# A two-layer encoder trunk on one core: seven instead of five pairs of the down projection as half-block products

### What is the reference?

```python
for l in range(DEPTH):                       # DEPTH = 2
    ...                                      # mixer, residual, RMSNorm -> h (512 x 1024)
    gu = jnp.einsum('bsd,df->bsf', h, w_gate_up[l])
    gate, up = gu[..., :FFN_HIDDEN], gu[..., FFN_HIDDEN:]
    y = jnp.einsum('bsf,fd->bsd', jax.nn.silu(gate) * up, w_down[l])
    x = x + rms_norm(y, post_ffn_g[l])
```

### Which lines change?

Seven pairs go through half-block products and eight tiles stay plain, where it was five and twelve. The chunks L10 and R10 are gone; L18 now stands between the fourth and the fifth pair, so no plain chunk stands between the P and the Q chunks. S2 and S4 are rounded in two portions (pairs 0 to 3, 4 to 6); S4 is written over A12, after the products that read A12. A Q chunk runs T1, T2, B22 in place of B22, T1, T2. The left rows 0 and 1 are squared and multiplied by the gain during the Q chunks, and the two accumulators of the last products are added up per bank before they go to the rows.

```diff
-    NP = 5
+    NP = 7
     K0_PLAIN = 2 * NP
-    DOWN = [("L", 10), ("P", 0), ("P", 1), ("L", 14), ("P", 2), ("P", 3), ("P", 4), ("L", 18),
-            ("Q", 0), ("Q", 1), ("Q", 2), ("Q", 3), ("Q", 4), ("R", 10), ("R", 14), ("R", 18)]
+    DOWN = [("L", 14)] + [("P", p) for p in range(4)] + [("L", 18)] + [("P", p) for p in range(4, NP)] + \
+        [("Q", p) for p in range(NP)] + [("R", 14), ("R", 18)]
...
+        H_HIGHS = [("S3", None), ("S1", None), ("S2", None), ("S4", EARLY), ("S4", LATE)]
+        H_LOWS = [("S3", None), ("S1", None), ("S2", EARLY), ("S4", EARLY), ("S2", LATE), ("S4", LATE)]
...
             def right_pair(l, p):
 
                 c = C_Q[p]
+                pe.wait_ge(pair_ready, pair_upto(l, c, Q_T1))
+                if p == 0:
+                    pe.wait_ge(h_ready, 6 * l + 4)
+                    pe.wait_ge(p7_added, 2 * (l + 1))
+                elif p == LATE[0]:
+                    pe.wait_ge(h_ready, 6 * (l + 1))
+                pair_product(l, c, Q_T1, "S1", 6, True, True)
+                pe.wait_ge(pair_ready, pair_upto(l, c, Q_T2))
+                if p < 2:
+                    pe.wait_ge(y_left_added, 4 * l + 2 * (p + 1))
+                pair_product(l, c, Q_T2, "S2", 0, True, True)
                 pe.wait_ge(pair_ready, pair_upto(l, c, Q_B22))
                 if p == 0:
-                    pe.wait_ge(h_ready, 4 * (l + 1))
                     pe.wait_ge(p1_kept, 2 * (l + 1))
                 pair_product(l, c, Q_B22, "S4", 4, True, False)
...
+                def s4_sums(pairs):
+
+                    s2, s4 = pairs_of(H_FULL["S2"], pairs), pairs_of(H_FULL["S4"], pairs)
+                    a12 = [pairs_of(t, pairs).bitcast(F32) for t in H_PARTS["A12"]]
+                    n = 6 * l + (2 if pairs == EARLY else 4)
+                    dve.wait_ge(w_done, upto(l, C_P[pairs[1] - 1], P_B21))
+                    dve.wait_ge(h_added, 6 * l + 2)
+                    tt(s4, a12[0], s2, ALU.subtract).then_inc(h_added, 1)
+                    dve.wait_ge(h_added, n + 1)
+                    tt(s4, s4, a12[1], ALU.add).then_inc(h_added, 1)
...
-                h_low("S3")
+                h_low(0)
                 for p in range(NP):
                     pair_sums(C_P[p])
                     pair_lows(C_P[p])
-                    if p < 4:
-                        h_sum(p)
-                for name in H_SUMS[1:]:
-                    h_low(name)
+                    if p < 2:
+                        s2_sum(p)
+                    elif p == 4:
+                        h_low(1)
+                    elif p == 5:
+                        s4_sums(EARLY)
+                        h_low(2)
+                h_low(3)
+                pair_sums(C_Q[0])
+                pair_lows(C_Q[0])
                 add_p7(0)
                 add_p7(1)
-                pair_sums(C_Q[0])
-                pair_lows(C_Q[0])
+                add_left(0)
+                add_left(1)
                 pair_sums(C_Q[1])
-                for r in range(ST):
-                    add_left(r)
+                add_left(2)
+                add_left(3)
                 pair_lows(C_Q[1])
+                s4_sums(LATE)
+                h_low(4)
                 for p in range(2, NP):
                     pair_sums(C_Q[p])
                     pair_lows(C_Q[p])
+                    if p == 2:
+                        h_low(5)
+                    elif p == 4:
+                        gain_a(2 * l + 1, range(2))
```

More of the change, by code:

```diff
@@ L50, in trunk @@
     C_P, C_Q = [[C_DOWN + DOWN.index((kind, p)) for p in range(NP)] for kind in "PQ"]
-    C_L_END, C_R0 = C_DOWN + DOWN.index(("L", 18)), C_DOWN + DOWN.index(("R", 10))
+    EARLY, LATE = (0, 4), (4, NP)
     P_B11, P_B21, P_T3, P_T4 = range(4)
-    Q_B22, Q_T1, Q_T2 = range(3)
+    Q_T1, Q_T2, Q_B22 = range(3)
     F0 = 2
@@ L197, in trunk, with pairs_of @@
                    "S1": (part_hi[:, NP:2 * NP, :], hid_hi[:, first_of_pair, right]),
-                   "S2": (part_hi[:, 2 * NP:3 * NP, :], part_lo[:, 0:NP, :]),
-                   "S4": (part_lo[:, NP:2 * NP, :], part_lo[:, 2 * NP:3 * NP, :])}
+                   "S2": (part_lo[:, 0:NP, :], part_lo[:, NP:2 * NP, :]),
+                   "S4": (hid_lo[:, second_of_pair, left], hid_hi[:, second_of_pair, left])}
         H_FULL = {"S3": hid_full[:, 1, first_of_pair, right], "S1": hid_full[:, 0, first_of_pair, right],
-                  "S2": part_full[:, 1, 0:NP, :], "S4": part_full[:, 1, 2 * NP:3 * NP, :]}
-        H_SUMS = ("S3", "S1", "S2", "S4")
+                  "S2": part_full[:, 1, NP:2 * NP, :], "S4": hid_full[:, 0, second_of_pair, left]}
+        H_HIGHS = [("S3", None), ("S1", None), ("S2", None), ("S4", EARLY), ("S4", LATE)]
+        H_LOWS = [("S3", None), ("S1", None), ("S2", EARLY), ("S4", EARLY), ("S2", LATE), ("S4", LATE)]
+        def pairs_of(t, pairs):
+            return t[:, slice(*pairs) if pairs else slice(0, NP), :]
+        p5 = part_full[:, 0, 2 * NP:2 * NP + 2, :], part_full[:, 1, 2 * NP:2 * NP + 2, :]
         def y_left_of(r):
-            return hid_full[:, r // 2, 4 + 2 * (r % 2):6 + 2 * (r % 2), left]
+            return hid_full[:, r % 2, 4:8:2, left] if r < 2 else hid_full[:, r % 2, 5:9:2, right]
         def in_two(t):
@@ L327, in trunk @@
         y_left_ready = sem("y_left_ready")
-        p5_added = sem("p5_added")
-        p6_added = sem("p6_added")
+        p5_kept = sem("p5_kept")
+        p56_added = sem("p56_added")
+        right_added = sem("right_added")
         y_b_added = sem("y_b_added")
@@ L442, in pair_raw @@
             kind, _ = DOWN[c - C_DOWN]
-            row, col = ((0, 0), (1, 0), (0, 1), (1, 1))[i] if kind == "P" else ((1, 1), (0, 1), (0, 0))[i]
+            row, col = ((0, 0), (1, 0), (0, 1), (1, 1))[i] if kind == "P" else ((0, 1), (0, 0), (1, 1))[i]
             return raw_half(l, c, col)[:, row * SE:(row + 1) * SE]
@@ L528, in load_half @@
                     elif kind_of(d) == "Q":
-                        sp.wait_ge(pair_ready, pair_upto(m, d, Q_T2))
+                        sp.wait_ge(pair_ready, pair_upto(m, d, Q_B22))
                     else:
@@ L592, in _ @@
                     load(l, c)
-                    r = c - C_P[2]
-                    if r == 0:
+                    if c == C_P[2]:
                         sp.wait_ge(w_done, upto(l, C_DOWN - 1, B22))
-                    if 0 <= r < ST:
-                        sp.dma_start(x_rows[:, r, :], x_spill[r * P:(r + 1) * P, :]).then_inc(x_back, 16)
-                    elif r == ST:
+                    for r, behind in enumerate((C_P[2], C_P[4], C_P[6], C_Q[0])):
+                        if c == behind:
+                            sp.dma_start(x_rows[:, r, :], x_spill[r * P:(r + 1) * P, :]).then_inc(x_back, 16)
+                    if c == C_Q[0]:
                         load_gain(gpost[:, :], post_ffn_g[l], gpost_landed)
@@ L912, in down_part @@
                 start = K0_PLAIN if kind == "L" or r >= 2 else None
-                last = wide_part(l, c, h, o, hid_left(r), range(k, k + 2), start, FT - 1)
+                last = wide_part(l, c, h, o, hid_left(r), range(k, k + 2), start,
+                                 FT - 1 if kind == "R" else None)
                 if r == last_row:
@@ L916, in down_part @@
                 elif k + 2 == FT:
-                    last.then_inc(y_b_done if kind == "R" else y_a_done, 1)
+                    if kind == "R":
+                        last.then_inc(y_b_done, 1)
             def pair_product(l, c, i, part, o, first, last):
@@ L936, in left_pair @@
                 pe.wait_ge(pair_ready, pair_upto(l, c, P_B21))
-                pair_product(l, c, P_B21, "A12", 0, False, False)
+                pair_product(l, c, P_B21, "A12", 0, False, True)
                 pe.wait_ge(pair_ready, pair_upto(l, c, P_T3))
                 if p == 0:
-                    pe.wait_ge(h_ready, 4 * l + 1)
+                    pe.wait_ge(h_ready, 6 * l + 1)
                 pair_product(l, c, P_T3, "S3", 6, True, True)
                 pe.wait_ge(pair_ready, pair_upto(l, c, P_T4))
-                pair_product(l, c, P_T4, "A22", 2, False, False)
+                pair_product(l, c, P_T4, "A22", 2, False, True)
             def right_pair(l, p):
                 c = C_Q[p]
+                pe.wait_ge(pair_ready, pair_upto(l, c, Q_T1))
[9 more added lines that the diff above has]
+                pair_product(l, c, Q_T2, "S2", 0, True, True)
                 pe.wait_ge(pair_ready, pair_upto(l, c, Q_B22))
                 if p == 0:
-                    pe.wait_ge(h_ready, 4 * (l + 1))
                     pe.wait_ge(p1_kept, 2 * (l + 1))
                 pair_product(l, c, Q_B22, "S4", 4, True, False)
[L953 to L960, removed]
             def down_rows(l, r, between=lambda: None):
@@ L1182, in _ @@
                                     pe.wait_ge(c11_u_ready, t_upto(l, FT - 2 + r, 0, 1))
-                                elif c == C_R0 and h == 0 and r == 2:
```

(90 more changed lines are left out.)

### Where does the old version spend its time?

The page is one execution under the profiler, slowest core; times in us unless marked ns, Lnnn a source line. Parts: engine busy times, 40 slices in busy tenths (PEclk is TensorE's granted clock), DMA queues, the critical chain, the costliest instruction groups (busy, mean ns, idle before and its releaser), DMA issues.

```text
span 1071.2 us, 17731 instructions
## 1 busy us (share of the span) xinstructions
PE 1062.2 (99%) x6728; PEld 953.9 (89%) x6728; DVE 743.7 (69%) x1207; ACT 622.0 (58%) x1223; POOL 527.5 (49%) x402
## 2 busy tenths in 40 slices
PE   9999999999999999999999999999999999999997
PEld 7888888999999999888878888889999999998886
DVE  4376644878888886876554756548888888868764
ACT  6767784756556554344457578757555555643441
POOL 4535264457666664223444344634666666632250
PEclk9999999999999999999999999999999999999999
DMA  8423213424334333565353222133333433427442
GB/s 295 148 59 99 76 46 97 157 79 120 99 100 119 96 103 119 196 207 186 98 154 114 79 79 80 59 107 110 111 110 97 119 101 98 119 88 258 142 152 78
DMA packets 149496, 127.24 MB, mean 119 GB/s; under 512 B 4122, under 2 KB 120356, under 8 KB 149412
## 3 DMA queue, kind: packets, MB, share of 16 engines
q1 hardware_dynamic: 149396, 126.11, 37.8%
q10 hardware_dynamic: 16, 0.00, 0.0%
HBM read 119.80 MB, written 6.29 MB: 118 GB/s over the span
## 4 chain that ended last, share of the span: by engine, by line
PE 97%; DVE 1%; ACT 1%; DMA 1%; issue 0%; SPq 0%; DVEq 0%; ACTq 0%
PE banks L686 30%; PE banks L688 30%; PE banks L687 30%; PE banks L751 2%; PE banks L779 2%; PE banks L695 1%; PE banks L764 1%; PE banks L1002 1%; PE banks L790 1%; DMA x_rows<-in_x_dram 1%; PE banks L797 0%; ACT junk L1222 0%; DVE x_rows L1753 0%; ACT junk L1269 0%; DVE banks L1742 0%
## 5 line engine op out<-in xcount | busy, mean ns | idle before, releaser
L624 POOL TENSOR_TENSOR w_lo<-raw,w_hi 128x512 fp32r<-128x512 f32 x164 | 222.7, 1384 | 340.7 <-ACT w_hi L1214 340.7
L642 POOL TENSOR_TENSOR w_lo<-raw,w_hi 128x512 fp32r<-128x512 f32 x200 | 261.7, 1319 | 145.7 <-ACT w_hi L1295 141.3
L686 PE MATMUL banks<-xg_hi,w_hi 128*128 128x256 f32 (+1 forms) x880 | 273.5, 311 | 0.0
L688 PE MATMUL banks<-xg_lo,w_hi 128*128 128x256 f32 (+1 forms) x880 | 271.3, 308 | 0.0
L687 PE MATMUL banks<-xg_hi,w_lo 128*128 128x256 f32 (+1 forms) x880 | 271.2, 308 | 0.0
L1295 ACT ACTIVATE w_hi<-raw 128x512 fp32r<-128x512 f32 x200 | 124.8, 631 | 115.3 <-DVE raw L2007 61.3
L688 PEld LDWEIGHTS banks<-xg_lo,w_hi 128*128 128x128 f32 x880 | 168.1, 191 | 8.5
L686 PEld LDWEIGHTS banks<-xg_hi,w_hi 128*128 128x128 f32 x880 | 168.1, 191 | 8.3
L687 PEld LDWEIGHTS banks<-xg_hi,w_lo 128*128 128x128 f32 x880 | 168.1, 191 | 7.5
L686 PE MATMUL banks<-s_part,w_hi 128*128 128x256 f32 x480 | 135.8, 283 | 0.0
L687 PE MATMUL banks<-s_part,w_lo 128*128 128x256 f32 x480 | 135.8, 283 | 0.0
(11 more groups left out here) (219 smaller groups left out, 2053.5 us busy)
## 6 DMA issues: line engine op xcount, KB each, us to landing
raw<-in_w_gate_up_dram SPq DMA_DIRECT2D x88, 512.0 KB, 4.2
raw<-in_w_down_dram SPq DMA_DIRECT2D x54, 512.0 KB, 4.3
raw<-in_w_in_dram SPq DMA_DIRECT2D x40, 512.0 KB, 3.8
raw<-in_w_out_dram SPq DMA_DIRECT2D x16, 512.0 KB, 3.4
x_spill<-x_rows SPq DMA_DIRECT2D x8, 512.0 KB, 4.9
x_rows<-x_spill SPq DMA_DIRECT2D x8, 512.0 KB, 6.3
raw<-in_w_down_dram SPq DMA_DIRECT2D x10, 256.0 KB, 2.6
x_rows<-in_x_dram SPq DMA_DIRECT2D x4, 512.0 KB, 7.6
```

The costliest lines, as they stand in the source:

```text
L624: last = tt(lo[:, piece], raw_half(l, c, h)[:, piece], hi[:, piece].bitcast(F32), ALU.subtract)
L642: tt(lo, full, hi.bitcast(F32), ALU.subtract).then_inc(w_ready, 1)
L686: mm(o, stat[0], mov[0], start=first, stop=False)
L688: return mm(o, stat[0], mov[1], start=False, stop=last)
```

### What were the times without the change?

| what | before |
|---|---|
| median of 3 runs | 1073.05 us (1073.04 to 1073.09) |
| the profiled execution: its time, its span | 1073.02 us, 1071.2 us |
| TensorE (PE) busy | 1062.2 us, 99% of the span, 6728 matmuls |
| VectorE (DVE) busy | 743.7 us, 69% |
| ScalarE (ACT) busy | 622.0 us, 58% |
| GpSimd (POOL) busy | 527.5 us, 49% |
| DMA | 127.24 MB, mean 119 GB/s |
| the chain that ended last | PE 97%, DVE 1%, ACT 1%, DMA 1% |

### Faster or slower?

The kernel now needs 1.2% more time.

The changed kernel takes 1086.12 us (median of four runs, 1085.64 to 1087.1) against 1073.05 us: a ratio of 1.0123, 95% interval 1.0106 to 1.0141. It is 13.1 us slower. The profiled execution took 1085.73 us, with a span of 1083.9 us, 12.7 us more than before. The granted clock of TensorE is 1.00 of full speed in both profiled executions.

The account below looks back on a forecast made before the run. TensorE was taken to bound the kernel, if VectorE keeps up: -5.3 us for matmuls saved, +5.0 for waits at Q2 and Q3, +3.4 for smaller waits, sum +3.1 us, so 1076.0 us, between 1071.0 and 1080.0.

Parts of the forecast that it names:

- The matmuls saved: Down projection: two more pairs in each of two layers remove 24 matmuls on TensorE, worth 5.3 us.
- The end of the layer: Layer end: order kept, VectorE has just time for its additions before the first right row is finished; no cost given.
- The wait before Q2: Q chunks: TensorE waits for VectorE's queue, 2.3 us at Q2 and 0.2 at Q3, 2.5 us a layer, 5 in all.
- The stops in the P chunks and at Q0: P chunks: P2's first factor 0.5 to 2 us late, add_p7 up to 1 us late; 1.7 us a layer for both.
- The way to the other side: VectorE runs ahead through the P chunks, some 1.2 us a layer stays at Q2: 1070.2 us; faster by over 0.2%: 0.17.

### Why was the prediction wrong?

I forecast 1076.0 us, between 1071.0 and 1080.0, and the kernel took 1086.1 us. The direction was right; the size was not, and the largest cost was missing from the sum.

**The matmuls saved: right.** Two more pairs in each of two layers remove 24 matmuls, worth 5.3 us. The trace has 6704 in place of 6728, at 0.227 us each, which makes 5.4 us.

**The end of the layer: the step that failed.** I wrote that the end of the layer keeps its order and that VectorE has just time for its additions there, and put no cost on it. I looked at VectorE alone. This is the main cause of the outcome: TensorE waited there for GpSimd. The last two plain chunks of the right half, R14 and R18, are used row by row, so the first row wants all four of their halves within its 5.4 us, and GpSimd needs 10.9 us for their low parts (eight pieces, 513.6 to 524.5 us in layer 0). In the kernel before, 10.9 us of products with the chunk R10 stood in front of that row and hid this work, with less than 0.2 us to spare; the change took R10 away. GpSimd's head start on the products also shrank, from 4.7 to 2.7 us in layer 0. In the changed kernel TensorE lost 4.2 us in that row in layer 0 and 4.9 us in layer 1. With GpSimd's low parts of these two chunks cut to 16 of 1024 columns the kernel took 1076.9 us, 9.2 us less, and TensorE ran through that row without a stop. How the loss divides between the missing products and the shorter head start no run shows. By an estimate from the times, 10.9 us less the head start less the 4.1 us that TensorE takes to the row's last quarter, the shorter head start is 2.0 of the 4.2 us in layer 0.

On an operation with two inputs in SBUF, the on-chip memory, of 128x512, GpSimd takes 1.35 us on average in the changed kernel and VectorE 0.69 us. The Trainium skill says in "GPSIMD Engine Reference", section "4.1 Engine selection", that GpSimd is about twice as slow as VectorE on elementwise operations of two inputs; the trace agrees, with 1.35 against 0.69 us. VectorE's work beside it is by an estimate a small part of the cost: four pieces of L18 took GpSimd 5.05 us, 1.26 us each, and eight at that rate would take 10.1 us in place of 10.9 us.

**The wait before Q2: the size was nearly right, its reason was not.** I forecast 2.3 us before Q2 and 0.2 us at Q3, 2.5 us a layer, from the list of what VectorE has to do between add_p7 and Q2's first factor. The trace has 2.0 us a layer for Q1 to Q3, of it 1.8 us before Q2, and VectorE took the 11.5 us from add_p7 to Q2's first factor that I gave it. (Less the 1.3 us by which it starts early, 11.5 us makes 10.2 and not the 10.3 us that I wrote.) I laid it to the missing plain chunk between the P and the Q chunks. With that chunk put back there, the gap before Q2 was the same (1.92 us from start to start) and the kernel took 1087.2 us. The timeline shows why: the chunk writes the banks that add_left reads, and add_left moved behind it. With the low parts cut short and S2's sums made later, the kernel took 1074.0 us; with S4's late sums moved behind Q2's factors as well it took 1073.0 us. So 1.0 us was gained of the 3.6 us lost before Q2 in both layers, and 1.1 us a layer is lost before Q3 instead. It is VectorE's work in the first Q chunks, not one missing cover.

**The stops in the P chunks and at Q0: within a few tenths.** I took 1.7 us a layer for the P chunks and for a late add_p7 together. The trace has 1.5 us before P1 and P2 and 0.4 us before Q0. I had the stop at P2 only, and read a length of 2.58 us for S2's sum from a row that was disturbed; at seven pairs it took 2.02 us, but twice, once ahead of P1 and once ahead of P2. With the sums made two chunks later both stops went and the kernel took 1084.6 us; about half of the 3.0 us returned elsewhere, 0.5 us of it in the first right row of layer 0 and 1.4 us before P3, L18 and Q5 in layer 1.

**The way to the other side did not come.** I gave 1070.2 us for the case that VectorE runs ahead and only 1.2 us a layer stays at Q2. Even with the low parts cut short the kernel took 1076.9 us, and with S2's sums and S4's late work moved as well 1073.0 us, the time of before.

**The sum.** My terms were -5.3 + 5.0 + 3.4 = +3.1 us. The traces give -5.4 for the matmuls, +4.0 for Q1 to Q3, +3.8 for P1, P2 and Q0, +0.3 for Q6, and +9.1 for the first right row: +11.8 us, against 12.7 us of span. The 9.1 us are what was not in my sum. The terms that I had come to +2.7 us in the traces. That this is near my +3.1 us (which makes 1076.1 us rather than the 1076.0 us that I gave) is partly luck: 1.0 us too much for Q1 to Q3 stood against 0.7 us too little for the other stops. So is the 1076.9 us of the kernel with the low parts cut short, since other stops grew by 0.8 us in it.

What stays open: 0.9 us of the difference is in no stop that I found. No kernel was run that makes the same low parts in full, but earlier or on another engine; the run with the low parts cut short shows what the work costs there, not what a better place for it would bring. Nor was the wait itself moved: `wide_part` waits for the low part of a half before its first matmul, though two of its three passes read only the high part.

### What carries over to other kernels?

When a change takes out a stretch of plain work, list for every engine, not only for the one that gets more to do, what that stretch was hiding; here GpSimd got less work in all (527.5 to 500.3 us) and cost the most. Compare the rate at which the consumer takes its pieces (four halves in 5.4 us) with the rate at which the producer makes them (2.7 us each), and ask how much of a head start is left, in the kernel before too: here it had less than 0.2 us to spare. Work that is moved away from one stop can make another: S2's sums moved later took 3.0 us of stops away and gave 1.5 us, and part of what it did not give lies in new stops where they ran beside GpSimd's low parts of L18.

### What did the runs show of the hardware?

VectorE and GpSimd slowed each other down when both worked from SBUF. Where GpSimd was idle, VectorE's S4 sum of 128x1024 took 1.22 us. With the plain chunk put back, the same operation ran beside GpSimd's low parts (468.95 to 477.5 us) and took 2.32 us, and the four pieces on GpSimd took 8.57 us in place of 5.05 us. At the tail of the changed kernel, beside GpSimd's last pieces:

```profile
520.20 3.19 DVE L1756 TENSOR_TENSOR hid_full<-hid_full,gpost 128x512 f32<-128x512 f32 x2
523.32 1.22 DVE L1760 TENSOR_SCALAR bias_a<-ssq_a 128x4 f32<-128x4 f32 x1
```

With GpSimd's pieces cut short, these two lines are 1.30 us and 0.16 us. VectorE's operations with one input in PSUM kept their 0.69 us beside GpSimd. The 2.58 us of S2's sum in the kernel before, from which I sized that step, began at 440.41 us, within a stretch of GpSimd's work (439.78 to 446.66 us); the same shape took 1.49 us elsewhere. The Trainium skill describes this in "SBUF — State Buffer", section "SBUF: two separate sides": a VectorE operation with two SBUF inputs and a GpSimd operation that reads SBUF share a port pair by an exclusive lock, and the one that comes second waits until the other's whole instruction is done. The trace agrees with a wait of about one GpSimd piece (1.26 us): 2.32 less 1.22 is 1.1 us. The 128x4 operation above has one input in SBUF and was longer by 1.06 us as well; it ended at 524.5 us, together with GpSimd's last piece.
